# Cache rows in the sample rounds: 128-column transposes with 64-partition copies in place of 64-column products with 128-partition copies

**Profiler page.** One profiled execution on the slowest core, in us unless ns is written; L12 is line 12 of the kernel. 1 busy time (PEld: TensorE's weight loads), 2 busy tenths in 40 slices (PEclk: granted clock), 3 DMA queues, 4 the chain that ended last, 5 costly groups with the idle time before them and its releaser, 6 DMA issues.

```text
span 1456.9 us, 21927 instructions
## 1 busy us (share of the span) xinstructions
PE 1378.5 (95%) x8462; PEld 656.7 (45%) x8462; DVE 631.9 (43%) x1574; ACT 323.6 (22%) x598; POOL 83.6 (6%) x126
## 2 busy tenths in 40 slices
PE   4999999999999999999999999999999999999997
PEld 2457777777776533333333333333333333333332
DVE  1174344478773754444234223422343233323333
ACT  3013222266650241111111111111111111111111
POOL 2201000222202100000000000000000000000000
PEclk9999999999999999999999999999999999999999
DMA  9976843544517869999999999999999999999995
GB/s 335 296 269 237 334 132 96 171 154 146 202 61 243 336 274 427 427 427 427 429 427 428 427 427 428 427 429 427 429 427 427 428 427 429 427 428 428 427 428 232
DMA packets 65571, 502.00 MB, mean 345 GB/s; under 512 B 6464, under 2 KB 12532, under 8 KB 40679
## 3 DMA queue, kind: packets, MB, share of 16 engines
q1 hardware_dynamic: 55056, 463.07, 77.0%
q0 software_dynamic: 10464, 38.23, 7.7%
HBM read 495.71 MB, written 9.15 MB: 347 GB/s over the span
## 4 chain that ended last, share of the span: by engine, by line
PE 46%; DMA 44%; DVE 5%; ACT 3%; issue 2%; POOL 0%; SPq 0%; DVEq 0%; ACTq 0%; POOLq 0%
DMA arena<-in_w_gu 42%; PE bank_v L1233 30%; PE bank_s L1233 14%; PE bank_s L1237 2%; DVE arena L1732 2%; ACT arena L2227 1%; DMA arena<-mod_rows 1%; DVE arena L1744 1%; DMA arena<-in_w_ada 1%; DMA x_rows<-in_x_sample 1%; DVE x_rows L1732 0%; ACT L2227 0%; DVE arena L1729 0%; DVE arena L1736 0%; ACT arena L1130 0%
## 5 line engine op out<-in xcount | busy, mean ns | idle before, releaser
L1233 PE MATMUL bank_v<-arena 128*64 128x512 f32 (+14 forms) x4916 | 814.1, 466 | 43.3 <-DMA arena<-in_w_gu 28.8
L1233 PEld LDWEIGHTS bank_v<-arena 128*64 128x64 f32 (+7 forms) x4916 | 333.6, 136 | 507.4 <-issue 364.3
L1233 PE MATMUL bank_s<-arena 128*64 128x512 f32 (+2 forms) x2004 | 422.5, 503 | 8.1 <-ACT arena L1130 6.6
L1233 PEld LDWEIGHTS bank_s<-arena 128*64 128x64 f32 (+2 forms) x2004 | 180.4, 142 | 196.9 <-issue 141.5
L1008 DVE TENSOR_SCALAR arena<-bank_v 128x512 f32<-128x512 f32 x32 | 22.1, 692 | 413.0 <-PE bank_v L1233 413.0
L1030 DVE TENSOR_TENSOR arena<-bank_v,arena 128x512 f32<-128x512 f32 x128 | 82.5, 686 | 122.7 <-PE bank_v L1233 122.7
L1127 ACT ACTIVATE arena<-arena 128x512 f32<-128x512 f32 x32 | 20.2, 630 | 387.1 <-DVE arena L1008 387.1
L1237 PEld LDWEIGHTS bank_s<-const_tables,arena 128*128 128x128 f32 (+3 forms) x605 | 71.1, 169 | 49.9 <-issue 33.8
L1237 PE MATMUL bank_s<-const_tables,arena 128*128 128x128 f32 (+3 forms) x605 | 92.4, 284 | 1.2 <-DVE arena L1732 0.4
L1035 DVE TENSOR_TENSOR x_rows<-x_rows,arena 128x512 f32<-128x512 f32 x128 | 82.8, 688 | 2.2
L1732 DVE TENSOR_TENSOR arena<-bank_v,arena 32x128 f32<-32x128 f32 (+10 forms) x124 | 46.8, 377 | 68.6 <-PE bank_v L1233 41.1
(11 more groups left out here) (126 smaller groups left out, 652.7 us busy)
## 6 DMA issues: line engine op xcount, KB each, us to landing
arena<-in_w_gu SPq DMA_DIRECT2D x128, 2048.0 KB, 24.1
arena<-in_w_dn SPq DMA_DIRECT2D x64, 2048.0 KB, 21.6
arena<-in_w_ada SPq DMA_DIRECT2D x12, 2048.0 KB, 12.5
arena<-in_w_in SPq DMA_DIRECT2D x10, 2048.0 KB, 11.4
arena<-in_state_win_kv POOLq DMA_DIRECT2D x8, 512.0 KB, 7.1
arena<-in_w_out SPq DMA_DIRECT2D x2, 2048.0 KB, 19.6
out_win_sample<-in_state_win_kv POOLq DMA_DIRECT2D x1, 4064.0 KB, 27.9
x_rows<-in_x_prompt POOLq DMA_DIRECT2D x4, 512.0 KB, 8.5
```

The costliest lines, as they stand in the source:

```text
L1233: return pe.matmul(out, l, r, start=first, stop=last)
```

**Timings so far.**

- median of 3 runs: 1461.81 us (1460.36 to 1463.41)
- span of the profiled execution, first to last instruction: 1456.9 us (no separate device time is recorded for it)
- PE busy: 1378.5 us (95%)
- DVE (VectorE) busy: 631.9 us (43%)
- ACT (ScalarE) busy: 323.6 us (22%)
- POOL busy: 83.6 us (6%)
- DMA: mean 345 GB/s, 427 GB/s in most of the second half
- granted TensorE clock, mean: 0.992

**Computes.**

```python
def _compress(k_rows, pe, w):           # k_rows (B, Tk, 2 groups, 64)
    B, Tk, G, Dh = k_rows.shape
    seg = k_rows.reshape(B, Tk // CMP_STRIDE, CMP_STRIDE, G, Dh)   # stride 16
    blocks = jnp.concatenate([seg[:, :-1], seg[:, 1:]], axis=2)
    return jnp.einsum('bnlgd,lde->bnge', blocks + pe[None, None, :, None, :], w)

def _nsa(q, q_rope, br_gates, rows, q_pos, o_win, p):
    kc = _rmsnorm(_compress(rows[:, :, 0], p['cmp_pe_k'], p['cmp_w_k']), p['k_norm_g'][0])
    vc = _compress(rows[:, :, 1], p['cmp_pe_v'], p['cmp_w_v'])
    o_cmp, p_cmp = _cmp_attention(q, kc, vc, q_pos)
    idx, valid = _select_blocks(p_cmp, q_pos, nsb)
    ...                                  # selected-block attention, window, gates
```

**Patch.** Per group, eight products of 64 columns against the identity become four transposes of 128 columns. The products put the two rows of a partition into the two halves of the partitions of the bank and the two KV groups into its columns; the transposes put the KV groups into the partition halves and the two rows into the columns. The halves are exchanged while copying out: four copies of 64 partitions by 256 elements, two of them from one half of the partitions to the other, in place of two copies of 128 by 256. The data in SBUF are the same.

```diff
--- before.py
+++ after.py
@@ -1549,12 +1549,9 @@
                     pe.wait_ge(sem(f"cache_rows_{r % 2}_{m2}"), 32 * (r // 2 + 1))
                     ring = "vs"[kind]
                     b = fill(pe, ring, ("cT", r, kind, m2))
-                    for g in range(2):
+                    for par in range(2):
                         for q in range(2):
-                            for par in range(2):
-                                c = kind * P + g * DH
-                                last = mm(b[par * DH:(par + 1) * DH, (2 * g + q) * P:(2 * g + q + 1) * P],
-                                          tv[2 * m2 + q][:, par, c:c + DH], ident, True, True)
+                            last = tr(b[:, (2 * par + q) * P:(2 * par + q + 1) * P], tv[2 * m2 + q][:, par, kind * P:(kind + 1) * P])
                     filled(ring, last)
 
             def keys(r, quads):
@@ -2092,8 +2089,10 @@
                 for m2 in [m2 for m2, kind in turned_groups(r, part) if kind == 0]:
                     b = got(("cT", r, 0, m2))
                     for g in range(2):
-                        copy(cTs[0][:, g, :, m2 * 32:(m2 + 1) * 32], b[:, g * 256:(g + 1) * 256].rearrange("p (s u) -> p u s", u=8),
-                             VD if g else None)
+                        for par in range(2):
+                            copy(cTs[0][par * DH:(par + 1) * DH, g, :, m2 * 32:(m2 + 1) * 32],
+                                 b[g * DH:(g + 1) * DH, par * 256:(par + 1) * 256].rearrange("p (s u) -> p u s", u=8),
+                                 VD if g and par else None)
 
             def compress(r, kind):
                 dst = (kc2, vc2)[kind]
@@ -2365,8 +2364,10 @@
                 for m2 in [m2 for m2, kind in turned_groups(r, part) if kind == 1]:
                     b = got(("cT", r, 1, m2))
                     for g in range(2):
-                        act(cTs[1][:, g, :, m2 * 32:(m2 + 1) * 32], b[:, g * 256:(g + 1) * 256].rearrange("p (s u) -> p u s", u=8),
-                            ACT.Copy, SD if g else None)
+                        for par in range(2):
+                            act(cTs[1][par * DH:(par + 1) * DH, g, :, m2 * 32:(m2 + 1) * 32],
+                                b[g * DH:(g + 1) * DH, par * 256:(par + 1) * 256].rearrange("p (s u) -> p u s", u=8),
+                                ACT.Copy, SD if g and par else None)
 
             def rows(r):
                 pass
```

**Predicted.** No engine was taken to bound the rounds alone, but a chain from TensorE to VectorE to ScalarE. Three times 1.6 plus four times 1.76 is 11.8 us, taken as 11: 1472.8 us, 8 in 10 between 1466 and 1478.

**After the run.** Run time went up by 1.6%.

The changed kernel takes 1485.34 us (median of 4, 1478.02 to 1488.56) beside 1462.61 us for the kernel before: ratio 1.0158, 95% interval 1.0136 to 1.0181. It is 23 us slower. A second group of four gave 1487.72 us and a ratio of 1.0194 (1.0169 to 1.0218). The eight executions of the changed kernel spread over 14.5 us, those of before over 3.5 and 7.3 us in the same two groups, and a longer time goes with a lower mean granted TensorE clock: 1478.02 us at 0.983, 1484.10 at 0.980, 1486.57 at 0.979, 1488.56 at 0.977, and in the second group 1484.70 at 0.980 and 1492.53 at 0.970.

A forecast was written before the change was run, and what follows sets the result against it.

The forecast's parts named there:

- The price of a copy: In the drains: 64 partitions by 256 cost VectorE 426 against 424 ns; the same taken of ScalarE's 383 ns.
- ScalarE in the middle of the rounds: Rounds 0 to 2: value-group copies 2.3 us longer delay the selected exponentials, so TensorE's turn comes 1.6 us later, three times.
- the sum: Over the rounds: three times 1.6 plus four times 1.76 is 11.8 us, taken as 11 us after some is caught.
- VectorE ahead of the compressions: Two key groups are drained right ahead of each compression, which starts 1.76 us later, four times.
- Some is caught by TensorE's quicker turns: In the rounds: TensorE's shorter work per group recovers part of the delay, 11.8 us becoming 11 us.
- The way to the other side: In the rounds: TensorE's order bounds, drains hide in waits, a third of 16 us returns, 1456 us; faster by over 0.2%: 0.06.

**Why the prediction was wrong.**

The forecast was 1472.8 us, 11 us over before; the kernel took 1485.3 us, 23 us over before. The main cause of the outcome: the copies of 64 partitions cost as much as those of 128 and there are twice as many; that lengthens the path by 11 to 12 us, and the waits it gives TensorE let its granted clock fall to 1.2 GHz in parts of the rounds, which costs 13 to 17 us more (between the medians of the runs without and with throwaway work in those waits). With TensorE's waits filled by throwaway transposes, the kernel took 1471.1 us in place of 1486.2, at a clock of 1.00 in the rounds in place of 0.91 and 0.85.

- **The price of a copy: right.** It was taken that half the partitions cost the same, 426 ns on VectorE (measured 422) and 383 on ScalarE (measured 379). For ScalarE no row before showed it; it was assumed.
- **ScalarE in the middle of the rounds, 1.6 us three times: right.** ScalarE copies out the next round's value groups ahead of the selected exponentials, and that was to push TensorE's turn of their result back by 1.6 us. It starts 6.72 us after the run of copies began in place of 5.15, 1.57 us later. With long drains in the middle of the rounds alone and the clock held, the kernel lost 0.38%, 5.5 us, for 4.8 in the sum.
- **VectorE ahead of the compressions, 1.76 us four times: right.** Two key groups are copied out right ahead of each compression, which waits for them. With long drains there and in round 0's first groups, and the clock held, the loss was 0.56%, 8.2 us (5.4 to 10.8), for 7.0 in the sum. Both places at once gave 0.75%, 11 us: what was forecast for the whole.
- **The step that failed: the sum took every duration at full clock.** TensorE's waits were counted as free, and they grow: before, no single wait in the rounds is over 1.1 us; in the changed kernel five waits for ScalarE come to 8.0 us, the longest 2.8. In two such stretches TensorE is busy 2.42 and 2.90 of 5 us and the granted clock of these slices is 0.65 and 0.75; then nine transposes take 2.21 us in place of 1.20 and the compression's 32 records 8.86 us in place of 7.13. The missing term is 13 to 17 us, more than the whole sum of 11, and it puts the time above the range, which ended at 1478. The profile before showed 1.00 through the rounds, with TensorE busy 176.6 of 185 us; that the change takes 16 us out of just that was written down as a gain, and its effect on the clock was not asked about. The Trainium skill ("TensorE: Matmul & The Clock Gate", HAM oscillation — how this bites in real kernels) tells of work that starts at the lower clock after TensorE has waited for a DMA. This trace agrees for the slow start; its waits are for ScalarE and VectorE, and none is over 2.8 us.
- **"Some is caught by TensorE's quicker turns", 0.8 us in the sum: not resolved.** With the four transposes and the short drains the time was 1.0013 times that of before, at a clock of 0.96 in the rounds; with the clock held 0.9990 (0.9977 to 1.0004). 16 us less of TensorE's work bring 3 us at most there. Conversely, with the long drains and the old products the kernel took 1482.3 us, nearly the whole loss, but at a clock that fell less. No run had long drains, old products and the clock held, so what the quicker turns catch beside long drains stays open. The way to the other side, TensorE's order bounding the rounds and 5 us coming back, did not happen: no run is faster than before beyond its interval.
- **The spread.** How much of the rounds runs at the lower level differs from one execution to the next. The changed kernel's ran from 1478.0 us (mean clock 0.983) to 1492.5 us (0.970), and with long drains on ScalarE alone two executions took 1467 to 1468 us (0.987) and two 1480 to 1481 us (0.977 and 0.978). A single number at full clock, with a range of 12 us, left no room for that.

What stays open: the total of TensorE's waits does not tell when the clock falls. The changed kernel with throwaway transposes and the kernel with transposes and short drains wait about as much in all (some 18 us), and one stands at 1.00 and the other at 0.96 in the rounds. The longest single wait goes with it in every profiled execution: 1.0 to 1.3 us in the seven at 1.00, 1.8 to 2.8 us in the six that stand between 0.85 and 0.96. That is a comparison of traces; no run varied the length of one wait. Why one execution falls and the next does not was not settled.

**What to carry to other kernels.**

Price a copy out of PSUM by its elements per partition: here 64 partitions by 256 took 422 ns on VectorE and 128 by 256 took 424, while 128 by 512 took 691. Splitting a copy by partitions doubled its cost, so what a layout with such a split saves on TensorE is paid by the drains. When a change takes work from TensorE or makes it wait, look in the profile at how busy it is in that stretch and ask for the price at the lower clock as well, as a term of its own and as width of the range. A test is cheap: write throwaway matmuls or transposes into a bank that is about to be overwritten, ahead of the wait, and see whether the time falls. Here it took 15 us off the changed kernel, but still left it 11 us behind the kernel before.

**What was not expected of the hardware.**

Adding work made the program faster: 1486.2 us became 1471.1 with throwaway transposes and 1472.2 with throwaway products. Transposes held the granted clock at 1.00 as products did. And one program, on one chip, gave times 13 us apart, in pairs, that differ in nothing recorded but the granted clock (0.987 and 0.977); only one of the four was profiled.
